# Stock of split weights: four split and four raw buffers instead of three and six, and a split order four units ahead from the thirteenth unit on

## The chip, the cores and the metric
One Trainium2 chip, one core of it. The metric is the device time of one execution in microseconds; the time of a kernel is the median of its runs.

## What is computed
The reference runs two blocks on an activation of 256 tokens by 1024 channels, all in float32. The first block has two layers. Each layer: RMS norm; one input projection of 1024 to 5956 columns; an attention whose keys are chosen by an index score (top 64 of 256), a gated linear recurrence (HGRN2, chunks of 64), both gated and merged; an output projection; RMS norm; a SwiGLU feed-forward part with 2816 hidden channels. The second block has one layer: its norms are modulated by `c_act @ ada_w + ada_b` (1024 by 6144), its mixer joins a forgetting attention and a depthwise convolution of 31 taps, and a SwiGLU part of the same size follows.

```python
for l in range(DEPTH):
    proj = rmsnorm(x, norm_mix[l]) @ w_in[l]
    ...
    merged = sigmoid(ga) * (y_attn @ w_proj_attn[l]) + sigmoid(gb) * (y_hgrn @ w_proj_hgrn[l])
    x = x + merged @ w_out[l]
    g, u = split(rmsnorm(x, norm_ffn[l]) @ w_ffn_in[l])
    x = x + (silu(g) * u) @ w_ffn_out[l]
```

## The kernel before
All weights go through one stream of 178 units (`UNITS`, numbered from 0). A unit is about 1 MB of weights: 128 partitions by 2048 columns, or fewer (`held`): ix0 and ix1, the index projections that open each of the first two mixers, have 1296 columns, and f, the third unit of the third block, 1024. To keep float32 accuracy each weight is split into a high and a low half and each product is three matmuls: high by high, low activation by high weight, low weight by high activation (`three`, L506 to L510; L581 to L583 for the units "tw" with the tokens on the partitions and 512 columns). One such unit is 48 matmuls of 256 columns.

Four queues work on the stream, each in its own written order:
- SP loads unit m into `raw[m % RAW]` (`load`) once VectorE has split the unit that lay there, `lo_at(m - RAW)`. Behind some loads of the feed-forward parts it also issues one of the 24 loads of the modulation weights (`load_ada`, two buffers, at L456); such a load waits until VectorE has summed the one before the last, and everything behind it in SP's queue waits too.
- ScalarE makes the high half, `w_hi` from `raw` (`split`, recorded under L953, the line of the helper `f`). It waits for the load and, because of the buffer, for `unit_done` of unit m - SPL.
- VectorE makes the low half, `w_lo` = raw - w_hi (`split`, L1425), behind the same wait.
- TensorE takes the units in order (`stream`, `half_unit`, `first_merges`, `first_outs`) as soon as `w_lo` of the unit is there.

On ScalarE and VectorE the splits stand at fixed places of their order between all the rest that they do: `step()` counts the units (`cur`), `here()` is `cur - 1`, and `split_ahead()` splits unit `here() + SPL`. `tick()` is both. I call such a place a slot. The wait in slot h is thus for TensorE's unit h, and the evacuation of unit h stands right behind it.

What the change and the prediction touch besides: in the first mixer the slot of unit 11, the y_tm of the first attention block (L1630) and TensorE's transposes of it (L721); at the end of each layer the residual adds (`xT`, L1889), the gained or shifted halves (L1479) and the sums of squares (L646), behind the split slots of the last units; in each attention `probs` and `row_max` (L1617 to L1623), the exponentials on ScalarE (`probs`, L953) and TensorE's transposes of them (L704); the modulation sums `ada_sum` on VectorE (L1678, L1681). In the third block VectorE computes the convolution (`conv_acc`, L1995) between these. `first_outs` runs the first three output units of the third block half by half, so it needs three split buffers at once; it counted them by `SPL`.

Of the kernel before, what the change touches and what calls it, by code (L numbers as in the profile page):

```python
# [18 lines left out]
F32R = mybir.dt.float32r  # L19
# [6 lines left out]
P = 128  # L26
# [17 lines left out]
LEVELS = (1, 2, 4, 8, 16, 32, 64)  # L44
LEVEL_BANK = (2, 3, 1, 2, 3, 0, 1, 2)

RAW = 6
SPL = 3
UC = 256


# [69 lines left out]
def dmas_of(m):  # L121
    return 2 if UNITS[m][0] == "merge" else 1
# [3 lines left out]
for _m in range(len(UNITS)):  # L126
    LANDED.append((LANDED[_m - RAW] if _m >= RAW else 0) + 16 * dmas_of(_m))

# [57 lines left out]
def build(nc, a, out):  # L186
    base = (nc.sbuf_base + 31) // 32 * 32

    def at(name, shape, dt, off_kb):
        return nc.alloc_sbuf_tensor_at(name, shape, dt, offset=base + int(off_kb * 1024))[:]  # L190


    raw = [at(f"raw{i}", [P, 2048], F32, 8 * i) for i in range(RAW)]
    wh = [at(f"w_hi{i}", [P, 2048], F32R, 48 + 8 * i) for i in range(SPL)]
    wl = [at(f"w_lo{i}", [P, 2048], F32R, 72 + 8 * i) for i in range(SPL)]
    xT = at("xT", [P, KC, T], F32, 96)
    hh = at("h_hi", [P, KC, T], F32R, 104)
    hl = at("h_lo", [P, KC, T], F32R, 112)
# [147 lines left out]

    landed = [sem(f"raw_landed{i}") for i in range(RAW)]
    ada_landed = [sem(f"ada_landed{i}") for i in range(2)]
    split_hi, split_lo, unit_done = sem("split_hi"), sem("split_lo"), sem("unit_done")

    def lo_at(m):

        return split_lo, m + 1
# [65 lines left out]
    def held(m):  # L419
        return 2048 if UNITS[m][0] in ("down", "merge") else (4 if UNITS[m][0] == "tw" else KC) * ncols(m)  # L420
# [38 lines left out]
    def load(sp, m):  # L459
        slot, done = raw[m % RAW], landed[m % RAW]  # L460
        if m >= RAW:
            sp.wait_ge(*lo_at(m - RAW))
        kind, b, name, c, w = UNITS[m]
        if kind == "merge":
            half = slot.rearrange("p (k n) -> p k n", n=UC)
            sp.dma_start(half[:, 0:4, :], block_cols(a["w_proj_attn"], b, c, w)).then_inc(done, 16)
            sp.dma_start(half[:, 4:8, :], block_cols(a["w_proj_hgrn"], b, c, w)).then_inc(done, 16)
        elif kind == "down":
            src = a["w_ffn_out"][b] if b < 2 else a["w_ffn_out_2"][0]
            sp.dma_start(slot.rearrange("p (k n) -> p k n", n=D),  # L470
                         src.rearrange("(k p) n -> p k n", p=P)[:, 2 * name:2 * name + 2, :]).then_inc(done, 16)
        else:
            src = {"tm": "w_in", "tw": "w_in", "fm": "w_in", "out": "w_out", "gate": "w_ffn_in", "up": "w_ffn_in"}[kind]
            if b == 2:
                src = {"w_in": "w_in_2", "w_out": "w_o_2", "w_ffn_in": "w_ffn_in_2"}[src]
            ks = slice(0, KC) if kind != "tw" else slice(0, 4) if first_half(UNITS[m]) else slice(4, 8)
            sp.dma_start(slot[:, 0:held(m)].rearrange("p (k n) -> p k n", n=w),
                         block_cols(a[src], 0 if b == 2 else b, c, w)[:, ks, :]).then_inc(done, 16)
# [24 lines left out]
    def _(pe):  # L503
        cur = [0]
# [7 lines left out]
        def merge_half(m, half):  # L512

            hi = wh[m % SPL].rearrange("p (k n) -> p k n", k=KC)
            lo = wl[m % SPL].rearrange("p (k n) -> p k n", k=KC)
            x_h, x_l = (yh_h, yh_l) if half else (ya_h, ya_l)
# [20 lines left out]
        def stream(count, before=None, between=None):  # L537

            for _ in range(count):
                m = cur[0]  # L540
                cur[0] += 1
                kind, b, name, _, _ = UNITS[m]
                w = ncols(m)
                n_k = {"down": 2, "tw": 4}.get(kind, KC)
                hi = wh[m % SPL][:, 0:held(m)]
                lo = wl[m % SPL][:, 0:held(m)]
                hi = hi.rearrange("p (k n) -> p k n", k=n_k)
# [191 lines left out]
        def out_block(m, k, n, x_h, x_l, kk):  # L739

            ws = (slice(None), k, slice(P * n, P * n + P))
            hi = wh[m % SPL].rearrange("p (k n) -> p k n", k=KC)
            lo = wl[m % SPL].rearrange("p (k n) -> p k n", k=KC)
            return three(bank(m)[:, T * n:T * n + T], hi[ws], lo[ws], x_h[:, kk, :], x_l[:, kk, :], k == 0 and n == 0,
                         k == KC - 1)

        def first_outs():

            m = cur[0]
            cur[0] += SPL  # L750
            pe.wait_ge(*a_lo.upto(2))
            for i in range(SPL):
                pe.wait_ge(*lo_at(m + i))
                for e, c in BANKS[m + i][1]:
                    pe.wait_ge(evac[e], c)
                for n in range(2):
                    for k in range(4):
                        out_block(m + i, k, n, ya_h, ya_l, k)
            for i in range(SPL):
                for k in range(4):  # L760
                    if i == 0:
                        pe.wait_ge(*c_lo.at(0, k))
                    for n in range(2):
                        mm = out_block(m + i, 4 + k, n, yc_h, yc_l, k)
                mm.then_inc(unit_done, 1)
# [166 lines left out]
        mm.then_inc(c_var.sem, 1)  # L932
        next(second)
        first_outs()
        pe.wait_ge(*c_rs.at(0))
        stream(1)
# [6 lines left out]
    def _(act):  # L943
        lane = Lane("act_lane")
        cur = [0]
# [6 lines left out]
        def f(out_, in_, func, **kw):  # L952
            return act.activation(out_, in_, func, **kw)  # L953

        def split(m):
            if m >= len(UNITS):
                return
            act.wait_ge(landed[m % RAW], LANDED[m])
            if m >= SPL:
                act.wait_ge(unit_done, m - SPL + 1)  # L960
            n = held(m)
            f(wh[m % SPL][:, 0:n], raw[m % RAW][:, 0:n], ACT.Copy).then_inc(split_hi, 1)

        def step():
            cur[0] += 1

        def split_ahead():

            split(cur[0] - 1 + SPL)

        def tick(n=1):

            for _ in range(n):
                step()
                split_ahead()
# [143 lines left out]
        def mixer(b, x_ready):  # L1119
# [10 lines left out]
            if b:  # L1130
                split_ahead()
            else:
                split(2)
                act.wait_ge(par_in, 64)
            step()
            split_ahead()
            rstd(rs, A[0][:, 0:T], D, n_ms.at(2 * b), n_rs)
            if b == 0:
# [274 lines left out]
    def _(dve):  # L1413
        lane = Lane("dve_lane")
        cur = [0]
        tt, ts_, stt = dve.tensor_tensor, dve.tensor_scalar, dve.scalar_tensor_tensor

        def split(m):
            if m >= len(UNITS):
                return  # L1420
            dve.wait_ge(split_hi, m + 1)
            if m >= SPL:
                dve.wait_ge(unit_done, m - SPL + 1)
            n = held(m)
            tt(wl[m % SPL][:, 0:n], raw[m % RAW][:, 0:n], wh[m % SPL][:, 0:n].bitcast(F32), ALU.subtract)\  # L1425
                .then_inc(split_lo, 1)
            lane.last = lo_at(m)

        def step():
            cur[0] += 1  # L1430

        def split_ahead(behind=(0,)):

            for n in behind:
                split(cur[0] - 1 + SPL - n)

        def tick(n=1):

            for _ in range(n):
                step()  # L1440
                split_ahead()
# [242 lines left out]
        def feed_forward(b):  # L1684
            if b < 2:
                dve.wait_ge(*cact_set.at(0))
            for i in range(FS):
# [3 lines left out]
                if shift:  # L1691
                    dve.wait_ge(*n_rs.at(5))
                    shifted_evac(sg[i].rearrange("p (c t) -> p c t", c=2), 0, True)
                    normalise(5, lambda k: gain[:, 1, k:k + 1], lambda k: mod[:, 3, k:k + 1])
                split_ahead()
                if late:
                    if i == 0:
# [44 lines left out]
        def mixer(b):  # L1742
# [26 lines left out]
            tt(ikr[:, :, DH:P], ikw[:, :, 0:DH], rot[:, :, 0:DH], ALU.add).then_inc(*lane.mark(i_rot))  # L1769
            dve.wait_ge(*lane.last)  # L1770
            split_ahead()
            normalise(2 * b, lambda k: pc("norm_mix", 8 * b + k))
            if b == 0:
# [367 lines left out]
```

## Time and profile before
| | |
|---|---|
| median of 3 runs (lowest to highest) | 1191.14 us (1190.63 to 1192.18) |
| the profiled execution | 1191.75 us, its span 1190.0 us |
| TensorE matmul busy | 1138.2 us, 96% of the span |
| VectorE busy | 858.1 us, 72% |
| ScalarE busy | 631.4 us, 53% |
| mean granted TensorE clock | 0.992 |
| DMA | 214.14 MB, mean 180 GB/s, highest of the 40 slices 347 GB/s |
| chain that ended last | TensorE 72%, VectorE 18% (w_lo 7%), ScalarE 7% |

Matmuls are pipelined and their ends are modelled, so each is shown longer than its distance to the next one, and TensorE counts as busy a little beyond its work. The mixers of the first block lie at about 0 to 235 us and 431 to 648 us, its feed-forward parts at 235 to 431 and 648 to 845; the third block's mixer at 845 to 972, its feed-forward part to 1177 us.

### The profile page before, as it was taken

The page shows a single profiled execution, that of the slowest core. Times are in us where ns is not written, and L with a number is a line of the kernel's source. Part 1 is how long each engine was busy: PE and PEld are TensorE (multiplying, and loading weights), DVE is VectorE, ACT ScalarE, POOL GpSimd, SP SyncE. Part 2 cuts the span into 40 slices and gives each one's busy share as a digit, 9 for nine tenths or more (in the row PEclk, how much of TensorE's full clock was granted, in tenths as well). Part 3 has the DMA queues.
Part 4 walks back from the last instruction along what each step waited for, and adds up shares of the span by engine and source line. Part 5 has one row for each costly group of instructions (what it writes and reads, how often), then busy time and mean ns, then how long its engine had stood idle before and what let it go on. Part 6 is the DMA issues. An engine that isn't in the chain of part 4 may idle for free.

```text
span 1190.0 us, 20981 instructions
## 1 busy us (share of the span) xinstructions
PE 1138.2 (96%) x8858; PEld 1102.4 (93%) x8858; DVE 858.1 (72%) x1376; ACT 631.4 (53%) x790; POOL 0.2 (0%) x4
## 2 busy tenths in 40 slices
PE   5999999999999999999999999999999989999996
PEld 5789899999999998998999999999989879999996
DVE  6996566777988879956667778887899756554443
ACT  7676366464443456764655544444687555433333
POOL 0000000000000000000000000000000000000000
PEclk9999999999999999999999999999999999999998
DMA  9555433756879554464437488795443333655511
GB/s 347 155 175 177 142 116 133 235 191 225 278 251 318 173 171 152 144 186 131 142 128 254 150 270 277 250 305 161 136 161 123 106 106 107 208 182 177 177 36 36
DMA packets 177613, 214.14 MB, mean 180 GB/s; under 512 B 3696, under 2 KB 160752, under 8 KB 177520
## 3 DMA queue, kind: packets, MB, share of 16 engines
q1 hardware_dynamic: 176800, 211.86, 54.5%
q8 instruction: 70, 1.15, 0.4%
q10 hardware_dynamic: 720, 0.94, 0.2%
q14 instruction: 23, 0.19, 0.1%
HBM read 211.74 MB, written 1.05 MB: 179 GB/s over the span
## 4 chain that ended last, share of the span: by engine, by line
PE 72%; DVE 18%; ACT 7%; issue 2%; DMA 1%; SPq 0%; DVEq 0%; ACTq 0%
PE stream L508 16%; PE stream L510 16%; PE stream L509 16%; DVE w_lo L1425 7%; PE steps L508 5%; PE steps L510 5%; PE steps L509 5%; ACT w_hi L953 3%; PE steps L714 1%; PE stream L735 1%; PE steps L864 1%; DVE conv_acc L1995 1%; DVE h_norm L1506 1%; DVE score L1597 1%; ACT probs L953 1%
## 5 line engine op out<-in xcount | busy, mean ns | idle before, releaser
L1425 DVE TENSOR_TENSOR w_lo<-raw,w_hi 128x2048 fp32r<-128x2048 f32 (+2 forms) x178 | 401.2, 2265 | 207.2 <-ACT w_hi L953 206.6
L953 ACT ACTIVATE w_hi<-raw 128x2048 fp32r<-128x2048 f32 (+2 forms) x178 | 336.3, 1893 | 287.9 <-PE stream L510 256.9
L508 PE MATMUL stream<-h_hi,w_hi 128*128 128x256 f32 x1576 | 451.2, 286 | 8.4 <-DVE w_lo L1425 7.4
L509 PE MATMUL stream<-h_lo,w_hi 128*128 128x256 f32 x1576 | 445.8, 283 | 0.0
L510 PE MATMUL stream<-h_hi,w_lo 128*128 128x256 f32 x1576 | 445.8, 283 | 0.0
L508 PEld LDWEIGHTS stream<-h_hi,w_hi 128*128 128x128 f32 x1576 | 302.2, 192 | 13.1 <-DVE w_lo L1425 10.8
L509 PEld LDWEIGHTS stream<-h_lo,w_hi 128*128 128x128 f32 x1576 | 302.4, 192 | 1.0 <-issue 1.0
L510 PEld LDWEIGHTS stream<-h_hi,w_lo 128*128 128x128 f32 x1576 | 302.2, 192 | 0.0
L508 PE MATMUL steps<-gu_hi,w_hi 128*128 128x256 f32 x528 | 149.8, 284 | 1.5 <-DVE gu_lo L1727 1.5
L509 PE MATMUL steps<-gu_lo,w_hi 128*128 128x256 f32 x528 | 149.4, 283 | 0.0
L510 PE MATMUL steps<-gu_hi,w_lo 128*128 128x256 f32 x528 | 149.4, 283 | 0.0
L508 PEld LDWEIGHTS steps<-gu_hi,w_hi 128*128 128x128 f32 x528 | 101.3, 192 | 2.1 <-issue 1.8
L509 PEld LDWEIGHTS steps<-gu_lo,w_hi 128*128 128x128 f32 x528 | 101.3, 192 | 0.0
L510 PEld LDWEIGHTS steps<-gu_hi,w_lo 128*128 128x128 f32 x528 | 101.3, 192 | 0.0
L1681 DVE SCALAR_TENSOR_TENSOR ada_sum<-ada_raw,c_act,ada_sum 128x256 f32<-128x256 f32 x168 | 81.5, 485 | 6.0
L953 ACT ACTIVATE gu_hi<-gu 128x512 fp32r<-128x512 f32 x33 | 20.8, 632 | 102.8 <-DVE gu L1723 98.7
L581 PE MATMUL stream<-w_hi,x_gained_hi 128*128 128x512 f32 (+1 forms) x96 | 37.3, 388 | 11.4 <-DVE w_lo L1425 11.4
L1995 DVE SCALAR_TENSOR_TENSOR conv_acc<-conv_in,params,conv_acc 128x256 f32<-128x256 f32 x90 | 38.9, 480 | 1.0
L1727 DVE TENSOR_TENSOR gu_lo<-gu,gu_hi 128x512 fp32r<-128x512 f32 x33 | 22.9, 693 | 23.0 <-ACT gu_hi L953 23.0
L508 PE MATMUL stream<-x_gained_hi,w_hi 128*128 128x256 f32 x128 | 36.8, 287 | 1.0 <-DVE x_gained_lo L1479 1.0
L509 PE MATMUL stream<-x_gained_lo,w_hi 128*128 128x256 f32 x128 | 36.2, 283 | 0.0
L510 PE MATMUL stream<-x_gained_hi,w_lo 128*128 128x256 f32 x128 | 36.2, 283 | 0.0
(307 smaller groups left out, 1634.9 us busy)
## 6 DMA issues: line engine op xcount, KB each, us to landing
raw<-in_w_ffn_in SPq DMA_DIRECT2D x66, 1024.0 KB, 5.5
raw<-in_w_in SPq DMA_DIRECT2D x54, 1024.0 KB, 5.4
raw<-in_w_ffn_out SPq DMA_DIRECT2D x33, 1024.0 KB, 5.3
ada_raw<-in_ada_w SPq DMA_DIRECT2D x24, 1024.0 KB, 6.6
raw<-in_w_out SPq DMA_DIRECT2D x8, 1024.0 KB, 5.1
raw<-in_w_proj_attn SPq DMA_DIRECT2D x8, 512.0 KB, 3.5
raw<-in_w_proj_hgrn SPq DMA_DIRECT2D x8, 512.0 KB, 4.6
raw<-in_w_o SPq DMA_DIRECT2D x4, 1024.0 KB, 5.2
```

What stands on the lines that cost most here:

```text
L508: pe.matmul(dst, w_h, x_h, start=start, stop=False, skip_group_check=True)
L509: pe.matmul(dst, w_h, x_l, start=False, stop=False, skip_group_check=True)
L510: return pe.matmul(dst, w_l, x_h, start=False, stop=stop, skip_group_check=True)
L581: pe.matmul(dst, h_h[:, k0 + k, ts], hi[:, k, :], start=k0 + k == 0, stop=False)
L714: mm = pe.matmul(pv[:, DH * h:DH * h + DH], prT[:, h, s, :], v[:, s, DH * h:DH * h + DH], start=s == 0, stop=s == qt)
L735: mm = pe.matmul(conv_bank[:, 0:T], diag[j], upad[:, 3, j:j + T], start=j == 0, stop=j == CONV_K - 1)
L864: mm = pe.matmul(level_bank(i)[:, c, :], kp[i % 2][:, c, :], qp[:, c, :].rearrange("p (n two h) -> p n two h", two=2, h=h)[:, :, 1, :], st ...
L953: return act.activation(out_, in_, func, **kw)
L1425: tt(wl[m % SPL][:, 0:n], raw[m % RAW][:, 0:n], wh[m % SPL][:, 0:n].bitcast(F32), ALU.subtract)\
L1681: ins = stt(acc, w[:, k, :], cact[:, k:k + 1], acc, ALU.mult, ALU.add)
L1727: tt(gu_l[i % 2].rearrange("p c t -> p (c t)"), gu, gu_h[i % 2].rearrange("p c t -> p (c t)").bitcast(F32), ALU.subtract).then_inc(*lane.m ...
L1995: ins = stt(cv[:, c, :], src, w, cv[:, c, :], ALU.mult, ALU.add)
```

## The change
`RAW` goes from 6 to 4 and `SPL` from 3 to 4; the 96 KB that both take together are the same, laid out anew. The lead, so far always `SPL`, becomes 3 while `cur` is below 13 and 4 from there on. Where it grows, at `cur` 12, both engines split one more unit, unit 15, behind unit 14. `first_outs` keeps its count of three. Nothing else is moved; what is computed is the same.

```diff
-RAW = 6
-SPL = 3
+RAW = 4
+SPL = 4
+FIRST_LEAD = 3
+LEAD_GROWS = 13
...
-    wh = [at(f"w_hi{i}", [P, 2048], F32R, 48 + 8 * i) for i in range(SPL)]
-    wl = [at(f"w_lo{i}", [P, 2048], F32R, 72 + 8 * i) for i in range(SPL)]
+    wh = [at(f"w_hi{i}", [P, 2048], F32R, 32 + 8 * i) for i in range(SPL)]
+    wl = [at(f"w_lo{i}", [P, 2048], F32R, 64 + 8 * i) for i in range(SPL)]
...
         def first_outs():
...
-            cur[0] += SPL
+            cur[0] += 3
...
+        def lead():
+            return FIRST_LEAD if cur[0] < LEAD_GROWS else SPL
+
         def split_ahead():
-            split(cur[0] - 1 + SPL)
+            split(cur[0] - 1 + lead())
+            if cur[0] == LEAD_GROWS - 1:
+                split(LEAD_GROWS - 1 + FIRST_LEAD)
...
         def split_ahead(behind=(0,)):
             for n in behind:
-                split(cur[0] - 1 + SPL - n)
+                split(cur[0] - 1 + lead() - n)
+            if cur[0] == LEAD_GROWS - 1:
+                split(LEAD_GROWS - 1 + FIRST_LEAD)
```

The first `split_ahead` is ScalarE's, the second VectorE's.

## Rows read from the trace of the kernel before
**Rows 1.** TensorE's waits: line, releaser, total us, times, longest; whole, then three windows.
```profile
PE stream L508 <- DVE w_lo L1425: 7.4, 8, 1.2
...
PE stream L508 <- DVE w_lo L1425: 1.9, 2, 1.2
...
PE stream L508 <- DVE w_lo L1425: 2.6, 3, 1.2
...
PE stream L508 <- DVE w_lo L1425: 0.6, 1, 0.6
```
**Rows 2.** Stretches: length; PE, PEld, DVE, ACT, POOL busy; clock, DMA share, GB/s.
```profile
436.00:500.00 64.00, 62.03 (x384) 54.53 (x382) 60.84 (x126) 45.53 (x68) 0.00 (x0) 1.00 0.51 154
860.00:905.00 45.00, 40.16 (x320) 38.62 (x319) 44.60 (x82) 38.25 (x54) 0.00 (x0) 1.00 0.50 163
300.00:400.00 100.00, 99.93 (x833) 99.73 (x832) 85.97 (x160) 41.75 (x38) 0.00 (x0) 1.00 0.78 257
```
**Rows 3.** Tile view of w_lo on VectorE: ns min/median/max, then forms.
```profile
L1425 DVE TENSOR_TENSOR w_lo<-raw,w_hi x178: 1219/2291/2339, 9.8 to 1161.8; 128x2048 fp32r<-128x2048 f32 x173, 128x1296 fp32r<-128x1296 f32 x4, 128x1024 fp32r<-128x1024 f32 x1
```
**Rows 4.** Timeline: start us, us, instruction, idle time before it; ScalarE at 18 us.
```profile
17.91 1.91 ACT L953 ACTIVATE w_hi<-raw 128x2048 fp32r<-128x2048 f32 x1 [0.60 <-PE stream L583]
```
**Rows 5.** Timeline of VectorE and TensorE, first mixer, 98 to 101 us.
```profile
98.18 0.69 DVE L1630 TENSOR_TENSOR y_tm<-steps,row_sum 128x512 f32<-128x512 f32 x1
...
100.40 0.60 PE L721 MATMUL steps<-consts,y_tm 128*128 128x128 f32 x4
```
**Rows 6.** Timeline of ScalarE, VectorE and TensorE, entry of the second mixer.
```profile
425.89 1.29 ACT L953 ACTIVATE w_hi<-raw 128x1296 fp32r<-128x1296 f32 x1 [2.14 <-PE steps L510]
...
427.21 1.51 DVE L1425 TENSOR_TENSOR w_lo<-raw,w_hi 128x1296 fp32r<-128x1296 f32 x1 [1.29 <-ACT w_hi L953]
428.64 1.28 DVE L1889 TENSOR_TENSOR xT<-steps,xT 128x512 f32<-128x512 f32 x2
...
431.39 0.33 PE L581 MATMUL stream<-w_hi,x_gained_hi 128*128 128x324 f32 x1
```
**Rows 7.** Timeline of VectorE and TensorE, entry of the third block.
```profile
840.44 2.29 DVE L1425 TENSOR_TENSOR w_lo<-raw,w_hi 128x2048 fp32r<-128x2048 f32 x1 [0.35 <-ACT w_hi L953]
...
845.42 0.36 PE L508 MATMUL stream<-x_shifted_hi,w_hi 128*128 128x258 f32 x1 [0.80 <-DVE x_shifted_lo L1479]
```
**Rows 8.** Timeline: last exponential of the second mixer's first block, and its transposes.
```profile
498.83 0.19 ACT L953 ACTIVATION_READ_ACCUMULATOR probs<-probs,row_max,qk_sumsq 128x1 f32 x1
...
499.07 0.44 PE L704 MATMUL steps<-consts,probs 128*128 128x128 f32 x2
```
**Rows 9.** The same in the third block.
```profile
911.12 0.19 ACT L953 ACTIVATION_READ_ACCUMULATOR probs<-probs,row_max 128x1 f32 x1
...
912.00 0.38 PE L704 MATMUL steps<-consts,probs 128*128 128x128 f32 x2
```
**Rows 10.** Stretches around TensorE's waits in the third block, columns as in rows 2.
```profile
901.30:904.60 3.30, 1.91 (x17) 1.74 (x16) 3.30 (x8) 3.03 (x4) 0.00 (x0) 1.00 0.80 250
904.60:908.10 3.50, 3.50 (x19) 3.50 (x19) 3.47 (x19) 1.25 (x1) 0.00 (x0) 0.51 0.41 110
945.60:949.00 3.40, 1.61 (x10) 1.21 (x9) 1.34 (x3) 2.27 (x4) 0.00 (x0) 1.00 0.74 236
974.00:979.40 5.40, 0.03 (x1) 0.06 (x1) 4.16 (x10) 3.36 (x9) 0.00 (x0) 0.72 0.40 158
```
**Rows 11.** DMA issues (KB each, median us to landing); timeline of SP and VectorE, 342 to 361 us.
```profile
raw<-in_w_ffn_in SPq DMA_DIRECT2D x66, 1024.0 KB, 5.5
...
342.79 0.37 SPq L456 DMA_DIRECT2D ada_raw<-in_ada_w  x1
348.90 0.37 SPq L470 DMA_DIRECT2D raw<-in_w_ffn_out  x1
...
356.48 0.35 DVE L1678 TENSOR_SCALAR ada_sum<-ada_raw,c_act 128x256 f32<-128x256 f32 x1
...
360.39 0.35 DVE L1678 TENSOR_SCALAR ada_sum<-ada_raw,c_act 128x256 f32<-128x256 f32 x1
```

More of the change, by code:

```diff
@@ L749, in first_outs @@
             m = cur[0]
-            cur[0] += SPL
+            cur[0] += 3
             pe.wait_ge(*a_lo.upto(2))
-            for i in range(SPL):
+            for i in range(3):
                 pe.wait_ge(*lo_at(m + i))
@@ L758, in first_outs @@
                         out_block(m + i, k, n, ya_h, ya_l, k)
-            for i in range(SPL):
+            for i in range(3):
                 for k in range(4):
@@ L1430, in step, with lead @@
             cur[0] += 1
+        def lead():
+            return FIRST_LEAD if cur[0] < LEAD_GROWS else SPL
         def split_ahead(behind=(0,)):
             for n in behind:
-                split(cur[0] - 1 + SPL - n)
+                split(cur[0] - 1 + lead() - n)
+            if cur[0] == LEAD_GROWS - 1:
+                split(LEAD_GROWS - 1 + FIRST_LEAD)
         def tick(n=1):
```

## Prediction
> **What bounds the kernel now.** I first read TensorE's waits by releaser. On VectorE's low halves (w_lo) TensorE's feature-major units wait 7.4 us in 8 places; of that, 1.9 us lie in the second mixer (436 to 500 us), 2.6 us in the third block (860 to 905) and 0.6 us at 1002 us [rows 1]; what is left, 2.3 us, lies in the first mixer, ahead of the thirteenth unit. So all that a deeper stock of split weights could take away outside the start is 5.1 us (1.9 + 2.6 + 0.6) from the thirteenth unit on.
>
> Then I read the stretches in which those waits lie. From 436 to 500 us VectorE is busy 60.8 of 64 us, from 860 to 905 us 44.6 of 45; in a feed-forward stretch it is busy 86.0 of 100 us and TensorE 99.9 [rows 2]. So the program has two regimes: the feed-forward parts are bound by TensorE, with w_lo ready ahead of time; the mixers' beginnings are bound by VectorE, in which the w_lo instruction (2.29 us for a full unit, [rows 3]) is one of a dense row. A deeper stock lets TensorE run ahead of VectorE; it takes no work from VectorE. The question in each place is what TensorE meets next.
>
> **Part 1: the waits in the first 13 units.** With four split buffers and a lead of three, the split at unit h waits for unit h-1 where it waited for unit h. At 17.91 us ScalarE had stood 0.60 us for unit 0 before splitting unit 3, and the table loads, sine and cosine follow back to back [rows 4]; VectorE waits for the cosine and is dense afterwards. That wait falls away; what then ends last is the landing of unit 3, the fourth transfer in a full queue, for which I leave 0.2 of the 0.6 us (an estimate). Taken: -0.4 us (bounds -0.6, 0). The next splits that start sooner on ScalarE (up to 3 us) feed nothing that VectorE waits for.
>
> **Part 2: the extra split.** When cur is 12 both engines split units 14 and 15. On VectorE the second one, 2.29 us, stands behind the first and ahead of y_tm, which ended at 98.87 us (98.18 + 0.69); TensorE took it up at 100.40 us, right at the end of its unit [rows 5]. Slack 1.53 us against 2.29: +0.8 us (bounds 0 and +0.9). TensorE will stand there for y_tm, and the following logits, exponentials and transposes hang on TensorE's place, so it passes through. On ScalarE the second split waits for unit 11, as the evacuation behind it does; it takes the room freed by the first, so nothing is added.
>
> **Part 3: the order of unequal units.** From there each split slot handles the next unit. Nearly all units are 2048 columns; ix0 and ix1 are 1296 (w_lo 1.51 us) and f is 1024 (1.22 us) [rows 3, 6]. So at two places the slot ahead of a critical chain changes its length.
> Entry of the second mixer: the w_lo at 427.21 us was ix1; now it is aq0, and its w_hi too is longer, 1.91 us [rows 4] against 1.29 [rows 6]. The residual add at 428.64 us starts as soon as w_lo ends, the gained halves follow, and TensorE starts the mixer's first unit at 431.39 us, next to no time behind them [rows 6]. The add now starts at about 430.1 us: 0.63 + 0.78 = 1.4 us later, and so does what hangs on it: TensorE's unit and the sum of squares. Behind it ScalarE (two splits, table load, logarithm) and VectorE are dense. Taken +1.4 us (bounds +0.5 and +1.5).
> Entry of the third block: the w_lo at 840.44 us was val0 and is now f, shorter by 1.07 us. Adds start 1.2 us earlier, and TensorE's wait of 0.80 us for x_shifted_lo ends [rows 7]: -0.9 us for everything behind. VectorE's next slot is longer by the same 1.07 us, but behind it VectorE waits for rstd, a chain of TensorE and ScalarE that hides it.
>
> **Part 4: what becomes of the 5.1 us.**
> Second mixer: TensorE starts its units up to 1.9 us sooner and then needs the exponentials. They ended at 499.02 us (498.83 + 0.19), behind row_max on VectorE; TensorE took them at 499.07 us, hence with no slack at all [rows 8]. row_max stands behind the same number of w_lo in VectorE's row. So the 1.9 us go to a wait for the exponentials: 0 (bounds -1.9, 0; I take the end that the row gives).
> Third block: the 2.6 us of w_lo waits and the 0.9 us together put TensorE 3.5 us ahead at its logits. The exponentials ended at 911.31 us, the transposes that need them began at 912.00 us [rows 9]; row_max stands ahead of them, and VectorE is dense before it [rows 2]. With VectorE 0.9 us earlier they end at 910.4: TensorE can be 1.6 us earlier (912.00 less 910.4), not 3.5. That includes the 0.9 us of part 3: -1.6 us (bounds -0.9, -3.5).
> The 0.6 us at 1002 us: the unit behind that one waits for gu_lo, which stands behind the same slots on VectorE, so that wait takes up what this one leaves: 0 (bounds -0.6, 0).
>
> **Part 5: the clock.** In the third block the granted clock is 0.51 from 904.6 to 908.1 us, the lower of the levels 1.2 and 2.4 GHz, behind a stretch in which TensorE stood 1.39 us (3.30 less 1.91); where it stood 5.37 of 5.40 us, from 974.0 us, the clock fell within the wait (0.72 in the mean); around the wait of 1.79 us (3.40 less 1.61) at 947 us it stays 1.00 [rows 10]. Now TensorE will stand 1.9 to 3.6 us before the exponentials: it ended unit v0 at 912.0 us, now 3.5 us earlier, and another 1.7 without the low stretch on v0 (3.5 us at half speed cost 1.7); the exponentials end at 910.4. This wait lies between the two that were followed by a fall. The one of before lay on unit v0; now it would be covered, but one behind the longer wait lies on work that nothing hides. Taken +1.5 us (bounds 0, +1.7): two of the three nearest rows fell.
> The Trainium skill (Perfetto Trace Analysis, Matmul Optimizations) says the engine "dynamically scales power based on utilization", and that matmuls should run back to back; by that, bunching units ahead of a longer wait pays for itself in part.
>
> **Part 6: transfers.** Four raw buffers: the load of unit m waits for w_lo of m-4 instead of m-6. In terms of old slots it is issued one unit later and needed one unit sooner. Landing takes 5.5 us at the median [rows 11], and four slots are some 23 us (a unit is 5.8, below), less what VectorE lags: the raw loads stay early. In the feed-forward parts the ada loads stand in the same SP queue, each behind a raw load. The one issued at 342.79 us now comes behind the raw load of 348.90, and the next one behind the raw load after that. Five transfers of 1.05 MB are then queued in one go; at 347 GB/s (the page's fastest slice, in the table) they land every 3.0 us from 354.4 on, so the ada loads, second and fourth, land at 357.4 and 363.4, where their sums began at 356.48 and 360.39 [rows 11]: VectorE is 0.9 and then 3.0 us late. Cover for the late sums: the w_lo behind them have one unit more of reserve than now, 48 matmuls of 0.12 us (99.9 us by 833, [rows 2]), 5.8 us. So 0 us (bound +4.4, if lateness adds up beyond that).
>
> **Sum.** -0.4 + 0.8 + 1.4 - 1.6 + 1.5 = +1.7 us on the profiled span of 1190.0 us (run 1191.75, 0.6 above the median 1191.14): 1192.8 at the median.
>
> **Rivals and their chances.** (A) The forecast, 1192.8: chance 0.42.
> (B) The same without a low stretch: +0.2, 1191.3. For it: 1.00 at 947 us. Chance 0.20.
> (C) The stock does what it is for, TensorE's lead is kept to the end: -5.1 and -0.9 -0.4 against +0.8 and +1.4: -4.2, 1186.9. It needs row_max to be off the path, which the exponentials' rows speak against [rows 8, 9]. The Trainium skill (Perfetto Trace Analysis, Optimization Strategy) says that consistent bubbles on the engine that should be saturated can mean that buffers for the next tile are lacking; by that rule this would be the result. The trace shows such repeated waits [rows 1], and a full VectorE beside them [rows 2]. Chance 0.11.
> (D) Slower: the ada sums. If the late sums of a layer add up and delay w_lo by more than its 5.8 us, the layer loses the rest; 8 us late in both makes 2 x 2.2 = 4.4 more: 1197.2. It decides only from 5.8 us on, and VectorE is 14% idle there [rows 2]. Chance 0.12.
> (E) The longer slot at the second mixer is absorbed (ScalarE's own row is what ends last) and the rest holds: between 1189.9 and 1191.4. Chance 0.15.
> That the lead isn't taken up at all is excluded by the order of the two split functions; it is the chain that decides.
>
> **Range and chances.** From (E)'s lower end to part of (D): 1189.6 to 1195.4. A measurement of this kernel tells 0.2% (2.4 us) from no change. Faster: (C), 0.10. Slower by over that (above 1193.5): (D) and the upper part of (A): 0.22. Within: 0.68.
>
> **What would show it.** Right: w_lo no longer among TensorE's releasers after 100 us; a wait for exponentials of 1 to 2 us near 499 us and 2 us or more near 909; residual adds of the second mixer about 1.4 us later behind a 2.29 us w_lo; f's w_lo ahead of the third block; a low clock stretch behind 910 us. What would make it wrong: the total of TensorE's waits falls by 4 us or more (C); TensorE waits for w_lo between 350 and 420 us, VectorE for ada_raw (D).

## The result, and the profile after

| | before | after |
|---|---|---|
| median of six runs each (lowest to highest), us | 1191.46 (1190.63 to 1192.18) | 1194.86 (1194.09 to 1196.77) |
| profiled execution, its span, us | 1191.75, 1190.0 | 1196.77, 1195.0 |
| mean granted TensorE clock in it | 0.992 | 0.988 |

The ratio after to before is 1.0031, 95% interval 1.0018 to 1.0044: the change costs 3.4 us, a little over the 0.2% below which a measurement of this kernel tells nothing. Forecast were 1192.8 us (+1.7) and a range to 1195.4: the direction is right and the time lies in the range, but the size is half of what was measured, and most of the chance (0.68) stood on a difference within 0.2%. The profiled execution of the changed kernel is the longest of its six (the others have spans of 1192.3 to 1194.3 us at clocks of 0.990 to 0.993), so its rows tell where time can go, and not how much goes there on average.

TensorE's waits by releaser, whole program, changed kernel (columns as in [rows 1]):
```profile
PE steps L706 <- ACT probs L955: 9.1, 4, 4.7
...
PE stream L510 <- DVE w_lo L1432: 2.3, 2, 1.2
...
PE steps L510 <- DVE gu_lo L1739: 2.3, 2, 2.0
...
PE steps L723 <- DVE y_tm L1642: 0.6, 1, 0.6
```
The waits for w_lo from the thirteenth unit on are gone: 2.3 us are left of the 7.4 of [rows 1], all in the first mixer. But the waits for the exponentials grew from 2.4 us in two places to 9.1 in four.

Timeline of the changed kernel at the five places that the prediction worked on: first mixer, entry of the second, its transposes, those of the third block, first down unit of the third block. VectorE and ScalarE:
```profile
100.32 0.69 DVE L1642 TENSOR_TENSOR y_tm<-steps,row_sum 128x512 f32<-128x512 f32 x1
...
428.17 2.29 DVE L1432 TENSOR_TENSOR w_lo<-raw,w_hi 128x2048 fp32r<-128x2048 f32 x1 [1.92 <-ACT w_hi L955]
...
430.38 1.28 DVE L1901 TENSOR_TENSOR xT<-steps,xT 128x512 f32<-128x512 f32 x2
...
843.09 1.22 DVE L1432 TENSOR_TENSOR w_lo<-raw,w_hi 128x1024 fp32r<-128x1024 f32 x1
...
494.59 1.28 ACT L955 ACT_TABLE_LOAD   x1
...
496.81 0.49 ACT L955 ACTIVATE probs<-probs,row_max,qk_sumsq 128x128 f32<-128x128 f32 x1 [0.94 <-DVE row_max L1633]
...
500.55 0.19 ACT L955 ACTIVATION_READ_ACCUMULATOR probs<-probs,row_max,qk_sumsq 128x1 f32 x1
```
TensorE:
```profile
101.07 0.65 PE L723 MATMUL steps<-consts,y_tm 128*128 128x128 f32 x4 [0.59 <-DVE y_tm L1642]
...
433.07 0.39 PE L583 MATMUL stream<-w_hi,x_gained_hi 128*128 128x324 f32 x1 [1.19 <-DVE x_gained_lo L1491]
...
500.79 1.09 PE L706 MATMUL steps<-consts,probs 128*128 128x128 f32 x8 [2.06 <-ACT probs L955]
...
913.38 0.90 PE L706 MATMUL steps<-consts,probs 128*128 128x128 f32 x3 [4.68 <-ACT probs L955]
...
1013.34 0.36 PE L510 MATMUL steps<-gu_hi,w_hi 128*128 128x256 f32 x1 [2.01 <-DVE gu_lo L1739]
```
Against [rows 5, 6, 8, 9] these are 0.7, 1.7, 1.7 and 1.4 us later than before; the last stood at 1009.79 us in the trace of before, so it is 3.6 later. In between lie the stretches that the order of the work doesn't explain. Stretches of the changed kernel behind the last three waits (columns as in [rows 2]):
```profile
501.50:505.00 3.50, 3.50 (x20) 3.50 (x19) 3.36 (x7) 3.47 (x5) 0.00 (x0) 0.55 0.59 225
...
913.30:918.50 5.20, 5.12 (x25) 5.12 (x26) 4.84 (x11) 4.33 (x12) 0.00 (x0) 0.52 0.00 0
...
1013.30:1017.30 4.00, 3.96 (x21) 3.99 (x22) 2.99 (x2) 3.25 (x3) 0.00 (x0) 0.57 0.31 109
```
The first and the last of them, in the kernel before:
```profile
501.50:505.00 3.50, 3.50 (x31) 3.50 (x31) 3.50 (x3) 2.58 (x4) 0.00 (x0) 1.00 0.10 32
...
1009.80:1013.80 4.00, 4.00 (x33) 4.00 (x34) 3.05 (x2) 3.21 (x3) 0.00 (x0) 1.00 0.28 115
```
In 4.0 us TensorE did 21 matmul records where it did 33. From unit to unit TensorE's place against before goes: +1.5 us behind 501 us, +2.2 behind 913, +1.5 behind 1013: 5.2 us in all, against a difference of 5.0 between the two spans. Against this profile of before, the order of the work alone (the extra split, the unequal units, the waits) comes to about zero; but this profile has a low stretch of its own on v0 [rows 10], and how much that hides is worked out behind the experiments.

### The profile page after: what moved, and what is told of

It reads as the page before. It is cut to its first block, busy times and chain, and to the rows that moved or that the text cites. A ratio compares the mean times of both kernels' runs of the same rounds, so it can differ in the third digit from the quotient of the medians.

```text
span 1195.0 us, 20980 instructions
## 1 busy us (share of the span) xinstructions
PE 1139.2 (95%) x8858; PEld 1105.1 (92%) x8858; DVE 858.4 (72%) x1376; ACT 631.1 (53%) x790; POOL 0.2 (0%) x4
## 3 DMA queue, kind: packets, MB, share of 16 engines
q8 instruction: 70, 1.15, 0.4%
## 4 chain that ended last, share of the span: by engine, by line
PE 69%; DVE 20%; ACT 7%; issue 3%; DMA 1%; SPq 0%; DVEq 0%; ACTq 0%
PE stream L510 15%; PE stream L511 15%; PE stream L512 15%; DVE w_lo L1432 7%; PE steps L510 5%; PE steps L511 5%; PE steps L512 5%; ACT w_hi L955 3%; DVE conv_acc L2007 2%; ACT probs L955 1%; PE steps L716 1%; PE stream L737 1%; PE steps L866 1%; DMA raw<-in_w_in 1%; DVE score L1609 1%
```

## The experiments

"Before" below is the kernel before on the same chip, beside each group of runs.

**Lead three throughout.**
```diff
-LEAD_GROWS = 13
+LEAD_GROWS = 1000
```


> The changed kernel with the lead left at three throughout: the buffers (four and four) stay, the extra split and the shifted slots are gone; each split only waits one unit less. My theory (the order of the splits costs, the buffers do not): no wait for y_tm near 101 us (0.7 gone), TensorE's first unit of the second mixer where it stood before (1.3 to 1.4 gone), the third block's x_shifted_lo wait of 0.8 us back; and no long wait for the exponentials (2.1 and 4.7 us in the changed kernel) because VectorE's low halves come where they came before. Sum: 1190.5 to 1191.5 us, 3.4 us under the changed kernel, within 0.2% of the kernel before. Rival 1 (four raw buffers or the new places of the buffers cost something): 1193 us or more, with the low halves late behind raw loads. Rival 2 (waits of ScalarE's and VectorE's splits for TensorE's units were on the path in the mixers): 1188 us or less.

Measured: 1190.40 us beside 1191.84, ratio 0.9990 (0.9981 to 0.9998); 4.5 us under the changed kernel. My theory came near the time (1190.5 to 1191.5), but not near how it comes about. In the first mixer two waits of TensorE are gone that the changed kernel and the kernel before have, 1.16 us for ya_lo near 140 us and 0.41 near 181: the splits ahead of them waited for a unit that TensorE had not done yet, and with a spare buffer they don't. The split ahead of ya_lo and ya_lo itself in the kernel before, then ya_lo in this one:
```profile
132.79 1.92 ACT L953 ACTIVATE w_hi<-raw 128x2048 fp32r<-128x2048 f32 x1 [6.67 <-PE stream L583]
...
138.96 0.68 DVE L1636 TENSOR_TENSOR ya_lo<-steps,ya_hi 128x512 fp32r<-128x512 f32 x1
```
```profile
133.82 0.69 DVE L1648 TENSOR_TENSOR ya_lo<-steps,ya_hi 128x512 fp32r<-128x512 f32 x1 [1.65 <-ACT ya_hi L955]
```
TensorE is 2.0 us ahead from there. At 366 us it loses that again, and in the second layer the same is gained and lost once more. The wait of 0.8 us for x_shifted_lo, expected back, stayed away. The timeline of VectorE in this kernel, and TensorE's waits from 240 to 430 us (line, releaser, total us, times, longest):
```profile
354.98 0.35 DVE L1690 TENSOR_SCALAR ada_sum<-ada_raw,c_act 128x256 f32<-128x256 f32 x1 [4.82 <-DMA ada_raw<-in_ada_w]
...
360.34 0.35 DVE L1690 TENSOR_SCALAR ada_sum<-ada_raw,c_act 128x256 f32<-128x256 f32 x1 [1.37 <-DMA ada_raw<-in_ada_w]
```
```profile
PE steps L510 <- DVE w_lo L1432: 2.2, 2, 1.9
```
So with four raw buffers the modulation loads are late for VectorE, and with a lead of three TensorE notices.

**Four raw buffers alone, on the kernel before.**
```diff
-RAW = 6
+RAW = 4
```


> The kernel before with four raw buffers instead of six and nothing else (three split buffers, lead three). My theory: a raw load is issued two units later and still lands before ScalarE needs it; modulation loads land later but their sums have cover: 1191 to 1192 us, within 0.1% of before, the same waits on TensorE. Rival (raw loads or late modulation sums are part of the 3.4 us that the change cost): 1193 us or more, with TensorE waiting for w_lo in the feed-forward parts.

Measured: 1207.18 us, ratio 1.0128 (1.0114 to 1.0142). My theory missed by 15 us, the largest miss of the study. The timeline of VectorE in this kernel, and TensorE's waits over the whole of it:
```profile
360.29 0.35 DVE L1678 TENSOR_SCALAR ada_sum<-ada_raw,c_act 128x256 f32<-128x256 f32 x1 [3.90 <-DMA ada_raw<-in_ada_w]
...
365.74 0.35 DVE L1678 TENSOR_SCALAR ada_sum<-ada_raw,c_act 128x256 f32<-128x256 f32 x1 [1.45 <-DMA ada_raw<-in_ada_w]
```
```profile
PE steps L508 <- DVE w_lo L1425: 11.4, 2, 6.1
```
The two waits of TensorE (5.2 us at 372, 6.1 at 792 us) and a low clock behind each make the loss: TensorE is 6.7 us behind after the first place and 15.7 after the second. The mechanism is that of rival D. With three split and four raw buffers the raw load, the modulation load behind it in SP's queue and VectorE's sum hang on a split that itself waits for TensorE: for the second of the two sums above, ScalarE's split, the raw load that follows VectorE's half of the same unit (over at 353.10 us), and the modulation load behind it.
```profile
348.55 1.92 ACT L953 ACTIVATE w_hi<-raw 128x2048 fp32r<-128x2048 f32 x1 [3.36 <-PE stream L510]
...
353.13 1.36 SPq L470 DMA_DIRECT2D raw<-in_w_ffn_out  x1
354.54 0.68 SPq L456 DMA_DIRECT2D ada_raw<-in_ada_w  x1
```
The changed kernel has the same four raw buffers and none of this loss: there VectorE waits 2.7 us for ada_raw between 240 and 430 us, TensorE not at all. Two things stand between the two kernels, and the run with lead three throughout tells them apart. It has the fourth split buffer without the fourth unit of lead, and VectorE waits as long for ada_raw (10.3 us there, 9.5 us here, from 240 to 430 us), but TensorE waits 1.9 and 1.6 us instead of 5.2 and 6.1, with no low clock behind them. So the fourth split buffer pays for most of the two missing raw buffers, and the fourth unit of lead for the rest.

**The extra split three units later.**
```diff
-LEAD_GROWS = 13
+LEAD_GROWS = 16
```


> The changed kernel with the lead growing three units later: the one extra split stands in another slot. All that lies behind unit 16 has the same order as in the changed kernel. My theory: the extra 2.29 us of VectorE no longer stand ahead of y_tm, so the wait of 0.6 us near 101 us goes and everything behind is 0.7 to 0.8 us earlier, if nothing dense hangs on the new slot: 1194.1 us, the rest of the cost (entry of the second mixer, low clock) unchanged. Rival (TensorE loses that time anyway at its next wait): 1194.9 us, a wait of the same size elsewhere before 235 us.

Measured: 1195.01 us, ratio 1.0026 (1.0017 to 1.0036) where the changed kernel has 1.0031. The time missed the expected 1194.1 us, but the trace does what was expected: no wait for y_tm at 101 us, no wait of that size elsewhere, TensorE 1.1 us earlier at the second mixer's entry than in the changed kernel (up to 0.4 of it from the start). In the medians a saving of 0.7 us can't be told from none. The trace shows something else: the same wait for the exponentials, 2.00 us, ends at 499.71 us, and this time the clock stays up:
```profile
500.00:504.00 4.00, 4.00 (x37) 4.00 (x36) 3.83 (x9) 3.97 (x5) 0.00 (x0) 1.00 0.61 226
```

**Matmuls in three waits.** The function is called ahead of the second mixer's transposes (18), of those of the third block (38) and of the third block's first down unit (17).
```diff
+        def filler(dst, n):
+            m = cur[0]
...
+            for _ in range(n):
+                pe.matmul((bank(m) if dst is None else dst)[:, 0:T], wh[m % SPL][:, 0:P], hh[:, 0, :], start=True, stop=True)
```


> The changed kernel with extra matmuls on TensorE (their results are overwritten) in three of its waits: 18 ahead of the second mixer's transposes of the exponentials (wait of 2.1 us at 501 us), 38 ahead of the third block's (wait of 4.7 us at 913 us), 17 ahead of the first down unit of the third block (wait of 2.0 us at 1013 us). They take no more time than the waits. My theory: the low clock that follows these three waits costs 1.5 + 2.2 + 1.5 us of the changed kernel; with TensorE busy in them the granted clock stays at 1.00 behind them and the kernel is 4 to 5 us faster than the changed one, 1190 to 1191 us. Rival 1 (the clock falls for another reason than the idle time ahead, or TensorE gives the time back at later waits): the clock or the end does not move, 1194 to 1195 us. Rival 2: one of the three alone matters, 1193 us.

Measured: 1192.68 us, ratio 1.0010 (1.0001 to 1.0019): 2.2 us under the changed kernel by the medians (2.5 by the ratios), where 4 to 5 were expected; its slowest run, 1193.63 us, is faster than the changed kernel's fastest, 1194.09. Stretches behind the three waits, and one behind the logits:
```profile
501.00:505.00 4.00, 4.00 (x36) 3.94 (x35) 3.79 (x10) 3.97 (x5) 0.00 (x0) 1.00 0.68 246
...
914.00:918.00 4.00, 4.00 (x36) 4.00 (x35) 3.71 (x9) 3.98 (x10) 0.00 (x0) 1.00 0.01 4
...
1010.00:1016.00 6.00, 6.00 (x51) 5.84 (x50) 4.89 (x3) 3.94 (x3) 0.00 (x0) 1.00 0.52 137
...
901.50:905.50 4.00, 4.00 (x24) 4.00 (x23) 4.00 (x10) 1.16 (x1) 0.00 (x0) 0.57 0.66 213
```
With TensorE busy in the waits the clock stays at 1.00 behind all three, and the kernel is faster though it does 73 matmuls more. That shows that idle time ahead of them makes the low stretches and that these cost time. The span is 4.1 us under that of the changed kernel's profile, the median only 2.2 under; two of these waits are not always followed by a low stretch (below), so an execution of the changed kernel need not have all three. The last of the four stretches is a low one that the changed kernel's profile does not have, behind a wait of 1.39 us that was not filled.

**One of the three only**, the 38 ahead of the third block's transposes.
```diff
-                filler(A[3], 17)
...
-                filler(None, 18)
...
         filler(None, 38)
```


> The changed kernel with one only of the three groups of extra matmuls (results overwritten): the 38 ahead of the third block's transposes of the exponentials, in the wait of 4.7 us near 913 us. In the profile of the changed kernel the clock is low for 6.8 us in and behind this wait, 4.9 us of it on work (2.2 to 2.5 us lost). My theory (this wait has been followed by a low clock in every profile so far that has it): the low stretch there is gone, and of the 2.2 us by which all three groups made the kernel faster most is from this one: 1192.8 to 1193.5 us. Rival (the three groups share it evenly): 1194.1 us, the low stretches behind the waits near 501 and 1013 us being as costly.

Measured: 1194.24 us (1192.34 to 1196.38), ratio 1.0027 (1.0016 to 1.0038): 0.6 us under the changed kernel, which is inside the uncertainty. It misses the expected 1192.8 to 1193.5 us and speaks for the rival, but settles nothing. In this trace, with waits of 2.08 us at 501 and 2.02 us at 1012 us, the clock fell behind the first and not behind the second, the other way round than with the extra split three units later:
```profile
1012.30:1016.30 4.00, 3.98 (x33) 4.00 (x34) 3.02 (x2) 3.24 (x3) 0.00 (x0) 1.00 0.30 104
...
501.00:505.00 4.00, 3.94 (x22) 3.94 (x23) 3.79 (x10) 3.97 (x5) 0.00 (x0) 0.61 0.66 242
```

**The longer slot alone, on the kernel before.** In both split functions:
```diff
-            n = held(m)
+            n = 2048 if m == 66 else held(m)
```


> The kernel before (three split and six raw buffers, lead three) with one unit of the second mixer, ix1, split over all 2048 columns by ScalarE and VectorE instead of 1296; the columns added are read by nothing. It does alone what the shifted slot did in the changed kernel: the split ahead of the residual adds near 427 us takes 2.29 instead of 1.51 us, and its high half 1.91 instead of 1.29. My theory: TensorE's first unit of the second mixer starts 1.3 to 1.4 us later and all behind it: 1193.1 us, 0.11% slower than before. Rival (something else is last at that place): 1191.8, not slower.

Measured: 1193.13 us beside 1191.72, ratio 1.0012 (1.0003 to 1.0021): +1.4 us. Timeline of TensorE in this kernel, its first unit of the second mixer and its transposes in the third block:
```profile
432.88 0.39 PE L581 MATMUL stream<-w_hi,x_gained_hi 128*128 128x324 f32 x1 [1.19 <-DVE x_gained_lo L1479]
...
912.92 1.09 PE L704 MATMUL steps<-consts,probs 128*128 128x128 f32 x8 [0.68 <-ACT probs L953]
```
The first stands 1.5 us behind [rows 6], with the wait that the changed kernel has there. As expected. The second shows what the low stretch on v0 cost in the profile of before. This kernel doesn't have it:
```profile
906.20:909.60 3.40, 3.40 (x31) 3.40 (x30) 3.37 (x19) 1.21 (x1) 0.00 (x0) 1.00 0.36 89
```
It is 1.6 us behind before at the logits (904.46 against 902.89 us) and only 0.9 at the transposes, where it waits 0.68 us for the exponentials: that stretch cost before 0.65 us.

**Less work for VectorE ahead of the row maxima.** In VectorE's split of the changed kernel:
```diff
-            n = held(m)
+            n = 128 if m in (75, 76) else held(m)
```


> The changed kernel with the low halves of two units of the second mixer (hq0 and hq1, split on VectorE at 484 and 493 us) cut to 128 of 2048 columns; so part of the low products of these units is left out of the computation. TensorE's work is the same; VectorE has 2 x 2.1 us less ahead of the row maxima of the second mixer's first attention block. My theory (VectorE's dense row sets when the exponentials come, so TensorE's extra lead ends in a wait for them): TensorE's wait of 2.1 us near 501 us goes, everything behind is 2.0 us earlier, and so is the low clock that follows it where it occurs (1.5 us): 1191.5 to 1192.9 us. Rival (the exponentials wait for TensorE's scores or for ScalarE, not for VectorE): the wait stays at 2 us, 1194.5 to 1195 us.

Measured: 1194.37 us, ratio 1.0022 (1.0013 to 1.0031), where 1191.5 to 1192.9 us were expected. Timeline of VectorE, ScalarE and TensorE in the second mixer of this kernel:
```profile
492.07 0.29 DVE L1629 CUSTOM_DVE_ANT_0 probs<-steps,sel_bias 128x128 f32<-128x128 f32 x1 [1.49 <-PE steps L698]
...
494.29 1.28 ACT L955 ACT_TABLE_LOAD   x1
...
495.58 0.49 ACT L955 ACTIVATE probs<-probs,row_max,qk_sumsq 128x128 f32<-128x128 f32 x1
...
499.57 1.09 PE L706 MATMUL steps<-consts,probs 128*128 128x128 f32 x8 [1.15 <-ACT probs L955]
```
The wait shrinks from 2.06 to 1.15 us, not to zero. VectorE was what ended last, but only by 0.94 us: that is how long ScalarE stood for row_max in the changed kernel (above). With VectorE's row shorter the maxima come 2.7 us earlier, VectorE itself stands 1.49 us for the scores, and ScalarE's row (an evacuation, then a table load of 1.28 us) ends last: the first exponential starts as soon as the table is there. So both theories hold in part, and a lighter VectorE would have given 0.9 us here.

**Lead by part.** Four split and four raw buffers, the lead four only inside the first two feed-forward parts.
```diff
+DEEP = (range(38, 62), range(103, 129))
...
+        upto = [3]
         def split_ahead():
+            h = cur[0] - 1
+            while upto[0] <= h + (4 if any(h in r for r in DEEP) else 3):
+                split(upto[0])
+                upto[0] += 1
```


> Four split and four raw buffers; the lead is three in the mixers and four only inside the feed-forward parts of the first two layers (slots 38 to 61 and 103 to 128; it grows by one extra split and shrinks by one slot without a split, both where VectorE has idle time). My theory: the run with lead three throughout gained 2.0 us in each of the first two mixers (the waits at 140 and 181 us and their likes are gone) and 1.1 us at the entry of the third block, and lost 2.5 us in each of the first two feed-forward parts, where VectorE waited 4.8 and 1.4 us for late modulation loads and TensorE then for w_lo; with one unit more of reserve there these losses go: 1186 to 1187 us, 0.4% to 0.5% faster than before. Rival 1 (the losses come from the lateness itself and the reserve does not cover it): 1190 us. Rival 2 (what is gained in the feed-forward parts goes into waits of the following mixer): 1188.5 us.

Measured: 1185.15 us (1184.03 to 1185.49), ratio 0.9943 (0.9931 to 0.9956): 6.6 us faster than the kernel before, a little better than expected. TensorE waits for nothing between 240 and 430 us. Its waits in the whole program of this kernel:
```profile
PE stream L509 <- DVE w_lo L1431: 7.4, 8, 1.2
...
PE steps L705 <- ACT probs L954: 3.0, 3, 1.2
...
PE steps L509 <- DVE gu_lo L1738: 1.4, 2, 1.2
```
The eight waits for w_lo are all back, 7.4 us as in [rows 1], and the kernel is 9.7 us (by the medians) faster than the changed one, which had removed six of them. What it gains are the 2.0 us per mixer, 1 us at the second mixer's first units and 1 us at the entry of the third block.

**The same, four in the third block too.**
```diff
-DEEP = (range(38, 62), range(103, 129))
+DEEP = (range(38, 62), range(103, 178))
```


> Lead by part as before (three in the first two mixers, four in the first two feed-forward parts), but four from slot 103 to the end, so in the third block too, as in the changed kernel. It takes the three w_lo waits (2.6 us) of the third block and the one near 995 us (0.6) away. My theory: TensorE's units there run together, the wait for the exponentials grows from 0.7 to 4.7 us (about 905 us) and the one for gu_lo from 1.2 to 2.0, both followed by a low clock of 2.2 and 1.5 us on work; in the order of the work itself 0.7 to 1.5 us are gained (f's shorter split at the entry, exponentials earlier). Sum: 1.5 to 3 us slower than with three in the third block, 1187 us (1186.3 to 1188.2). Rival (the deeper stock pays once it is out of the mixers of the first two layers): 1184.5 us or less.

Measured: 1187.75 us beside 1190.93, ratio 0.9971 (0.9961 to 0.9981), against 0.9943 for lead by part: 2.6 us by the medians, 3.3 by the ratios. TensorE's waits and the stretches behind the two that grew:
```profile
PE steps L705 <- ACT probs L954: 7.0, 3, 4.7
...
PE steps L509 <- DVE gu_lo L1738: 2.3, 2, 2.0
```
```profile
905.00:911.00 6.00, 5.97 (x30) 5.97 (x31) 5.60 (x12) 5.16 (x11) 0.00 (x0) 0.54 0.00 0
...
1005.40:1009.40 4.00, 3.98 (x21) 4.00 (x22) 3.01 (x2) 3.24 (x3) 0.00 (x0) 0.59 0.31 106
```
So the third block alone pays for the fourth unit of lead what my theory says: the w_lo waits are gone, the waits behind them longer, and the clock low behind these.

**Lead by part, with matmuls in two waits.** 11 ahead of the third block's logits, 44 ahead of its feed-forward part.
```diff
+        filler(None, 11)
...
+                filler(None, 44)
                 pe.wait_ge(*sh_lo.at(1))
```


> The same with lead by part, and extra matmuls on TensorE (results overwritten) in two waits of the third block that every version has: 11 ahead of the logits (wait of 1.4 us near 900 us) and 44 ahead of the feed-forward part's first unit (wait of 5.4 us near 977 us). My theory: the low clock (0.51, 3.4 us at a time) that falls in or behind these two waits goes. Behind the long wait 4.1 us at half speed cost 2.0 us in the kernel before; behind the short one 3.5 us cost 1.7, where it occurs: 1.8 to 3.5 us faster than the same without the extra matmuls, 1183 to 1185 us. Rival (the clock falls nevertheless or the low stretch moves to another wait): under 0.8 us faster.

Measured: 1184.47 us (1183.18 to 1184.53), ratio 0.9935 (0.9923 to 0.9948). By the medians that is 0.7 us under lead by part, which the intervals don't tell from nothing; the forecast of 1.8 to 3.5 us failed. Stretches behind the long wait, and behind one of 1.78 us that was not filled:
```profile
972.00:976.00 4.00, 3.88 (x29) 3.44 (x29) 3.87 (x9) 2.79 (x7) 0.00 (x0) 1.00 0.00 0
...
941.70:946.00 4.30, 4.30 (x23) 4.30 (x24) 3.03 (x8) 3.85 (x9) 0.00 (x0) 0.60 0.17 57
```
The low stretch behind the 5.4 us wait is gone; another stands behind the wait of 1.78 us, at which all other profiles have 1.00. Whether filling one wait makes a fall at another more likely, or this is chance, stays open.

## Why the prediction was half right

*Parts 1 and 2.* TensorE is level with before at unit 3 and +0.7 at unit 13, with a wait of 0.59 us for y_tm: forecast -0.4 and +0.8. The second is shown; the first is within what the starts of two executions differ by (0.5 us), so it is neither.

*Part 3.* Entry of the second mixer: forecast +1.4, measured +1.3 in the changed kernel and with the long slot alone (+1.4 by its median). Entry of the third block: forecast -0.9, measured -0.9.

*Part 4.* The second mixer's transposes are 1.7 us later than before, as much as its first unit was: the 1.9 us of w_lo waits became a wait of 2.06 us for the exponentials, forecast 0. The third block's transposes: 1.4 us later than before where TensorE had been 3.1 later ahead of the block's entry, so -1.7 for a forecast of -1.6. Of this 0.65 us is the low stretch of before on v0, which most executions of before need not have (it stands in 2 of 11 profiles). The wait for the exponentials there is 4.68 us, longer than the 1.9 to 3.6 of part 5. The 0.6 us at 1002 us went into the wait for gu_lo (1.21 to 2.01 us). The run with less work for VectorE shows a limit of the argument: VectorE ended last by 0.94 us only, then ScalarE.

*Part 6.* Forecast 0, and TensorE of the changed kernel never waits there. VectorE's two sums began at 357.67 and 363.65 us, where the loads were forecast for 357.4 and 363.4. The argument (the unit more of reserve hides the late sums) holds, but it names half of the cover: four raw buffers without the spare split buffer and without the longer lead cost 15.3 us, with the buffer alone (lead three throughout) TensorE waits 1.9 and 1.6 us, with both it doesn't wait. That I then expected four raw buffers alone to cost nothing forgot my own condition.

*Part 5 is the step that failed.* The term for the clock was too small. It took one low stretch, behind the third block's wait, at +1.5 with 1.7 as upper bound. The profile shows low clock behind three waits, 1.5 + 2.2 + 1.5 = 5.2 us. Two were to be had from the text itself: it forecast a wait of 1 to 2 us for the exponentials near 499 us and said that gu_lo's wait takes up 0.6 us, and priced the clock at neither. Behind the third block's wait of 4.68 us two low stretches followed each other. Over the executions the term is smaller: the median is 3.4 us up, and matmuls in the three waits took back 2.2. Most of the other 1.2 us is the order of the work. It comes to -0.2 us against a profile of before that lost 0.65 to a low stretch, so to about +0.5 against an execution of before without one (an estimate from these two numbers); and the kernel with the three waits filled, whose mean granted clock over its executions is that of before (0.993 in both), is still 0.8 us over before by the medians. That puts the clock at 2.2 to 2.9 us of the 3.4, and the order of the work at the rest; the runs don't split it further.

By the rule quoted there (the Trainium skill, Perfetto Trace Analysis, Matmul Optimizations) matmuls should run back to back. The traces agree: 1.00 behind the filled waits, 0.52 to 0.57 behind the same waits left empty in the changed kernel, though in two of eight cases of the shorter ones the clock stayed up (last section). The rule behind rival C, that consistent bubbles can mean a lack of buffers (the Trainium skill, Perfetto Trace Analysis, Optimization Strategy), holds here in another place than it seemed: with a lead of three the fourth buffer was worth 2.0 us per mixer where the split's own wait for the buffer was in the way (near 140 and 181 us), and nothing at the waits for w_lo.

## What to carry over

In this kernel a deeper stock ahead of TensorE removed the waits that the profile names for it, and gave nothing where the engine that makes the stock, VectorE, is busy all the time: several short waits became one long one, and behind a long one the clock took a price of its own. Ask of a buffer separately what the relaxed wait gives and what the longer lead gives: here the spare buffer made the kernel 6.6 us faster with the lead kept short in the mixers, and 3.4 us slower with the lead long throughout. Where an edit takes away two covers of one transfer, price each with the other gone.

## What was not expected of the hardware

How often the granted clock fell to its lower level (0.51, 1.2 of 2.4 GHz) in or behind a wait of TensorE, in the profiles of all twelve kernels, at these places, wherever the wait was left empty of extra matmuls:

| wait of TensorE | places | followed by a low stretch |
|---|---|---|
| 1.4 us, logits of the third block | 11 | 2 |
| 1.8 us, ya_lo of the third block | 12 | 1 |
| 2.0 to 2.1 us, near 501 and 1013 us | 8 | 6 |
| 4.7 us and more, between 366 and 995 us | 17 | 17 |

The waits of 1.94 and 1.64 us that the run with lead three throughout has at 366 and 779 us stand in no row of the table; no low stretch followed them. A low stretch was 3.4 us long and cost up to 1.7 us, or two followed each other (three behind the 6.1 us wait at 792 us). The same instruction with the same wait has it in one profile and not in another, so one profile may show 5.2 us of it where the median has less: the six executions of the changed kernel spread over 2.7 us, at clocks from 0.988 to 0.993, those with the lower clock by and large the longer.
